# Thirty-two shared tokens instead of sixteen on fetched expert rows, in a two-block transformer kernel

## The chip, the cores and the metric
The kernel runs on one core of one Trainium2 chip. The metric is the device time of one execution in microseconds, the median of several runs. A core has five engines that run their own instruction streams and wait for one another by semaphores: TensorE (PE), VectorE (DVE), ScalarE (ACT), GpSimd (POOL) and SyncE (SP), which here only issues transfers; 16 DMA engines move the data.

## The reference
Two transformer blocks over 512 tokens (16 meta tokens go ahead of them in the first block), float32, model width 1024. The first block has a convolution branch and latent attention, and then this mixture of experts, in which all that the change touches lies:

```python
q = (xb @ wq).reshape(C, HEADS, 2, DK_HALF)
s = einsum('chpd,hpnd->chpn', q, keys)           # 8 heads, two sets of 128 keys
sv, si = top_k(s, 16)                            # per head and half
cand = sv[:, :, 0, :, None] + sv[:, :, 1, None, :]
top_s, sel = top_k(cand.reshape(C, HEADS, 256), 16)
eidx = ...                                       # 16 of 16384 experts per head
g = softmax(top_s)
act = gelu(einsum('chkd,cd->chk', u_tab[eidx], xb))
out = einsum('chkd->cd', (g * act) * v_tab[eidx])
```
So each token picks 8 x 16 = 128 experts, and each expert is a row of 1024 numbers in u and one in v. The second block (sparse latent attention, a recurrent branch, a gated merge) and the last norm follow.

## The kernel before
**Three-part products.** Every large matrix product is done in three matmuls per 128 x 128 tile of weights: high part of the weights by high part of the data, high by low, low by high (lines 524 to 526; 930 to 932 for the spilled ones). ScalarE makes the high part of a weight tile (line 1343), GpSimd or, for every second tile of the experts, VectorE makes the low part (lines 2725 and 1930). A weight tile is 512 KB, SP loads it into a ring of four buffers.

**Two ways to the experts.** The first 144 of the 512 tokens use fetched rows, the other 368 dense products.
For the first 128 tokens (FETCH) a token is a partition: for each of its 128 picks one indirect DMA on GpSimd's queue (line 2851) brings one row of u per partition (512 KB), VectorE multiplies it with the token and sums (line 2383), and later it brings the row of v, which VectorE adds with its weight to a sum in PSUM (line 2403).
For the next EXTRA = 16 tokens, SHARED = 128 / 16 = 8 partitions share a token, each with 16 of its picks: 16 rows of u (line 2388) and 16 of v (line 2395). Their parts are added in a product with a matrix of zeros and ones (token_of, line 984).
The order is in fetch_picks(): 128 u rows, eight v rows, the extra u rows, the other v rows, the extra v rows. Forty-two u rows are taken early, while routing runs. fetch_schedule() spreads the others by weights of 10 and 7 over the dense products up to the fourth V tile of the last group but one (PICKS_AT). GpSimd issues LEAD = 4 picks ahead; a row has one of six buffers (NFETCH) and is fetched when the row six back is used up (lines 2835 on).

For the dense tokens all 16384 experts are multiplied: 16 groups of 1024 experts, each with eight U tiles and eight V tiles. A gate matrix is zero where an expert was not picked. Nine groups (SPILLED) have their U products done early, 72 tiles, beside routing and scatter (lines 926 to 937); ScalarE applies gelu (line 1622), and SP stores the result in DRAM (a_scratch). The other seven have them in the main loop, EXPERTS, a fixed list of 184 products with the V tiles. There VectorE multiplies the activations with the gates (line 2439), ScalarE makes the high part (WTH, line 1665), VectorE the low part (WTL, line 1930), TensorE multiplies with V, and VectorE adds to h (line 2454).

**Scatter.** The gates for the dense tokens are made four tokens (a quad) at a time: VectorE compares an iota with the indices (lines 2330 and 2340), ScalarE scales (line 1595), TensorE multiplies (line 911), ScalarE copies to gs (line 1607). Each 32 tokens (a block) SP writes 2 MB to g_scratch, and a group's gates of 1.5 MB come back from there (gr). The arrays of the dense part are laid out from token 128 on: 384 columns (REST) in twelve blocks (BLOCKS). The first 16 columns belong to tokens on rows; products start at column 16 (EXTRA), and GpSimd blanks the 16 in the first block (gates_blank).
drive_routing() writes out by hand the order of the 72 spilled tiles, routing steps, quads and early picks: three thirds with 15, 14 and 13 tiles beside 128 tokens of scatter each, after 30 tiles ahead of them. The first third begins at step EXTRA // 8 of 16.

## Time and profile before
| | |
|---|---|
| median of 3 runs | 2046.15 us (2045.97 to 2048.5) |
| profiled execution, span from first to last instruction | 2043.7 us |
| outside the span, by the median | 2.4 us |
| busy in the span | PE 2008.1 (98%), DVE 1501.3, ACT 994.2, POOL 1050.2 us |
| moved by DMA | 435.31 MB, mean 213 GB/s |
| chain that ended last | PE 87%, DVE 7%, issue 2%, DMA 1%, ACT 1% |

The profiled execution's own time is given as its span alone; the runs' times lie 2.3 us and more above it. Busy times are added up over a program that goes through stages with different limits, and a matmul counts as busy until its modelled end, though the next has begun; so the stages and the starts are to be read, not only the sums.

### The profile page before, as it was taken

The numbers are of one execution on the slowest core, as the hardware profiler recorded it, in microseconds if no ns is written. First come the engines' busy times: TensorE is split into PE (matmuls) and PEld (weight loads), VectorE is DVE, ScalarE is ACT, GpSimd is POOL, SyncE is SP. The second block draws the span as 40 slices with busy tenths as digits, with TensorE's granted clock in tenths as the row PEclk, the third lists the DMA queues.
The fourth block names the chain that finished last, engine by engine and source line by source line (L and its number), as shares of the span: only waits on it lengthen the run. The fifth ranks groups of instructions, "written<-read, shape, count | busy, mean of one in ns | idle before, by whom it ended". The sixth has DMA issues, their size and how long they took to land.

```text
span 2043.7 us, 31764 instructions
## 1 busy us (share of the span) xinstructions
PE 2008.1 (98%) x11815; PEld 1800.5 (88%) x11815; DVE 1501.3 (73%) x2840; ACT 994.2 (49%) x1825; POOL 1050.2 (51%) x615
## 2 busy tenths in 40 slices
PE   9999999999999999999999999999999999999998
PEld 8746889999999999999999999999877787877787
DVE  6237538979898479999989999997686635067763
ACT  4337433367789743333333333334556652255643
POOL 3213456864445567776766677674334444411242
PEclk9999999999999999999999999999999999999999
DMA  5330225776678899999999999996322223210021
GB/s 206 81 101 12 73 93 162 254 248 227 216 262 285 315 360 373 387 386 374 356 368 353 383 382 392 358 398 225 115 71 93 83 93 103 94 41 32 21 83 62
DMA packets 152855, 435.31 MB, mean 213 GB/s; under 512 B 14464, under 2 KB 62720, under 8 KB 150528
## 3 DMA queue, kind: packets, MB, share of 16 engines
q1 hardware_dynamic: 111232, 282.29, 39.1%
q0 software_dynamic: 41472, 151.01, 19.7%
q8 instruction: 95, 1.56, 0.3%
q14 instruction: 56, 0.46, 0.1%
HBM read 391.28 MB, written 41.97 MB: 212 GB/s over the span
## 4 chain that ended last, share of the span: by engine, by line
PE 87%; DVE 7%; issue 2%; DMA 1%; ACT 1%; POOL 0%; SPq 0%; DVEq 0%; ACTq 0%
PE bank L524 18%; PE bank L526 18%; PE bank L525 18%; PE bank L930 4%; PE bank L932 4%; PE bank L931 4%; PE bank L911 3%; PE bank L1152 2%; PE bank L699 1%; DVE wide L2403 1%; PE wide L1175 1%; PE wide L1163 1%; PE bank L1175 1%; PE bank L793 1%; PE bank L795 1%
## 5 line engine op out<-in xcount | busy, mean ns | idle before, releaser
L2725 POOL TENSOR_TENSOR wl<-wraw,wh 128x1024 fp32r<-128x1024 f32 x272 | 675.0, 2486 | 705.9 <-ACT wh L1343 703.5
L1343 ACT CAST wh<-wraw 128x1024 fp32r<-128x1024 f32 x360 | 375.2, 1045 | 166.7 <-PE bank L526 137.4
L524 PE MATMUL bank<-WTH,wh 128*128 128x368 f32 x1024 | 337.8, 330 | 7.5 <-issue 7.5
L525 PE MATMUL bank<-WTL,wh 128*128 128x368 f32 x1024 | 336.7, 329 | 0.0
L526 PE MATMUL bank<-WTH,wl 128*128 128x368 f32 x1024 | 336.7, 329 | 0.0
L524 PE MATMUL bank<-AXH,wh 128*128 128x368 f32 (+1 forms) x832 | 300.3, 361 | 1.6 <-ACT wh L1343 1.5
L526 PE MATMUL bank<-AXH,wl 128*128 128x368 f32 (+1 forms) x832 | 296.9, 357 | 0.0
L525 PE MATMUL bank<-AXL,wh 128*128 128x368 f32 (+1 forms) x832 | 296.8, 357 | 0.0
L930 PE MATMUL bank<-AXH,wh 128*128 128x368 f32 x576 | 196.1, 340 | 9.3 <-issue 4.8
L524 PEld LDWEIGHTS bank<-WTH,wh 128*128 128x128 f32 x1024 | 192.4, 188 | 10.7 <-issue 10.7
L2851 POOL DMA_INDIRECT fetched<-in_u_rows,diag x144 | 162.5, 1128 | 65.2 <-DVE fetched L2383 39.1
L525 PEld LDWEIGHTS bank<-WTL,wh 128*128 128x128 f32 x1024 | 192.4, 188 | 0.0
L526 PEld LDWEIGHTS bank<-WTH,wl 128*128 128x128 f32 x1024 | 192.4, 188 | 0.0
L932 PE MATMUL bank<-AXH,wl 128*128 128x368 f32 x576 | 190.8, 331 | 0.0
L931 PE MATMUL bank<-AXL,wh 128*128 128x368 f32 x576 | 190.8, 331 | 0.0
L524 PEld LDWEIGHTS bank<-AXH,wh 128*128 128x128 f32 x832 | 156.3, 188 | 20.0 <-ACT wh L1343 4.0
L525 PEld LDWEIGHTS bank<-AXL,wh 128*128 128x128 f32 x832 | 156.3, 188 | 16.2 <-issue 1.7
L2851 POOL DMA_INDIRECT fetched<-in_v_rows,diag x144 | 150.4, 1045 | 38.9 <-issue 31.7
L526 PEld LDWEIGHTS bank<-AXH,wl 128*128 128x128 f32 x832 | 156.3, 188 | 15.1
L2403 DVE SCALAR_TENSOR_TENSOR wide<-fetched,diag,wide 128x1024 f32<-128x1024 f32 x127 | 162.9, 1283 | 7.5 <-DMA fetched<-in_v_rows,diag 3.7
L930 PEld LDWEIGHTS bank<-AXH,wh 128*128 128x128 f32 x576 | 109.4, 190 | 12.9 <-issue 11.9
L1930 DVE TENSOR_TENSOR wl<-wraw,wh 128x1024 fp32r<-128x1024 f32 (+1 forms) x92 | 110.3, 1199 | 4.0 <-ACT wh L1343 1.8
(558 smaller groups left out, 4055.8 us busy)
## 6 DMA issues: line engine op xcount, KB each, us to landing
wraw<-in_wstream SPq DMA_DIRECT2D x360, 512.0 KB
g_scratch<-gs SPq DMA_DIRECT2D x12, 2048.0 KB, 8.4
gr<-g_scratch SPq DMA_DIRECT2D x15, 1536.0 KB
a_scratch<-tmp SPq DMA_DIRECT2D x72, 184.0 KB
tmp<-a_scratch SPq DMA_DIRECT2D x46, 184.0 KB
sq<-a_scratch SPq DMA_DIRECT2D x26, 184.0 KB
shifted<-hc_scratch SPq DMA_DIRECT2D x12, 270.0 KB, 4.8
fetched<-in_u_rows,diag POOLq DMA_INDIRECT x144
```

The lines of the kernel that those rows point to most:

```text
L524: pe.matmul(o, w1, x1, start=n == 0, stop=False)
L525: pe.matmul(o, w1, x2, start=False, stop=False)
L526: m = pe.matmul(o, w2, x1, start=False, stop=n == len(ks) - 1)
L911: mm = pe.matmul(bank[:, i * 128:i * 128 + 128], hots[q % 4][1][:, i, :], hots[q % 4][0][:, i, :], start=True, stop=True, skip_group_check ...
L930: pe.matmul(o, w1s[:, c:c + 128], AXH[:, k, FETCH + EXTRA:S], start=k == 0, stop=False)
L931: pe.matmul(o, w1s[:, c:c + 128], AXL[:, k, FETCH + EXTRA:S], start=False, stop=False)
L932: mm = pe.matmul(o, w2s[:, c:c + 128], AXH[:, k, FETCH + EXTRA:S], start=False, stop=k == KT - 1)
L1343: act.copy(wh[n % NSPLIT][:, :], wraw[n % NRAW][:, :]).then_inc(*w_hi.tell(n))
L1930: return dve.tensor_tensor(lo, src, hi.bitcast(F32), ALU.subtract)
L2403: dve.scalar_tensor_tensor(wide[1][:, :], flat, eweight[:, s:s + 1], wide[1][:, :], ALU.mult, ALU.add).then_inc(*picked.tell(("v", s)))
L2725: return pool.tensor_tensor(lo, src, hi.bitcast(F32), ALU.subtract)
L2851: pool.indirect_dma_start(fetched[buf][:, :], None, u_rows if what in ("u", "u2") else v_rows, bass.IndirectOffsetOnAxis(ap=(eidx if what ...
```

## The change
The part of the fetched rows that partitions share takes 32 tokens instead of 16 (EXTRA = 32), so four partitions (SHARED = 4) share a token, each with 32 picks: 32 extra rows of u and 32 of v. 160 tokens are on rows, and 352 on dense products (DENSE, REST). The arrays of the dense part now begin at the first dense token: products, gelu, gates, parts of WT and the additions go over columns 0 to 352, the DRAM scratch for gates has eleven blocks, and the scatter begins with the second block of the routed tokens (ROUTED = 384 are still routed; the first third's begin is now step 4). Blanking falls away. The small arrays of the shared part no longer fit in diag and have a tile of their own. WTH and WTL keep their size. The 251 picks that fetch_schedule() spreads become 283.

```diff
@@ -42,10 +42,13 @@
 FETCH = 128
-REST = S - FETCH
+EXTRA = 32
+SHARED = 128 // EXTRA
+DENSE = FETCH + EXTRA
+ROUTED = S - FETCH
+REST = S - DENSE
 BLOCKS = REST // 32
-EXTRA = 16
-SHARED = 128 // EXTRA
+LAST_BLOCK = ROUTED // 32 - 1
 EARLY_PICKS, LEAD, NEARLY, NFETCH = 42, 4, 3, 6
@@ -143,7 +146,7 @@
     hdram = nc.dram_tensor("hc_scratch", (4, 128, HCOLS), F32, kind="Internal").ap()
-    adram = nc.dram_tensor("a_scratch", (128, SPILLED * 8, REST - EXTRA), F32, kind="Internal").ap()
+    adram = nc.dram_tensor("a_scratch", (128, SPILLED * 8, REST), F32, kind="Internal").ap()
     edram = nc.dram_tensor("e_scratch", (EXTRA, SHARED, 3, EXTRA), F32, kind="Internal").ap()
@@ -245,8 +248,9 @@
     egate, eact, eweight = diag[:, 1, :], diag[:, 2, :], diag[:, 3, :]
-    shared = diag[:, 4, 0:3 * EXTRA]
-    eidx2, eact2, eweight2, token_of = (diag[:, 4, (3 + x) * EXTRA:(4 + x) * EXTRA] for x in range(4))
+    extra_rows = sb(P, "extra_rows", [128, 7 * EXTRA])
+    shared = extra_rows[:, 0:3 * EXTRA]
+    eidx2, eact2, eweight2, token_of = (extra_rows[:, (3 + x) * EXTRA:(4 + x) * EXTRA] for x in range(4))
     eidx2 = eidx2.bitcast(U32)
@@ -269,7 +273,7 @@
     sm = rb[:, 0:16].rearrange("p (a h) -> p a h", a=2)
-    ijgT = sb(B, "ijgT", [128, 3, REST])
+    ijgT = sb(B, "ijgT", [128, 3, ROUTED])
     B1 = ExitStack()
@@ -285,8 +289,8 @@
     C = ExitStack()
-    WTH = [sb(C, f"WTH{i}", [128, 8, REST], F32R) for i in range(2)]
-    WTL = [sb(C, f"WTL{i}", [128, 8, REST], F32R) for i in range(2)]
+    WTH = [sb(C, f"WTH{i}", [128, 8, ROUTED], F32R)[:, :, 0:REST] for i in range(2)]
+    WTL = [sb(C, f"WTL{i}", [128, 8, ROUTED], F32R)[:, :, 0:REST] for i in range(2)]
     gr = [sb(C, f"gr{i}", [128, BLOCKS, 8 * 32]) for i in range(2)]
...
@@ -553,8 +556,8 @@
         full = lambda name, *freed: (FULL, [name], [freed])
-        later = lambda name, *freed: ([(FETCH + EXTRA, S)], [name], [freed])
-        weighted = lambda name, *freed: ([(EXTRA, REST)], [name], [freed])
+        later = lambda name, *freed: ([(DENSE, S)], [name], [freed])
+        weighted = lambda name, *freed: ([(0, REST)], [name], [freed])
         halves_of = lambda name, *freed: (CH, [(*name, 0), (*name, 1)], [[(s, (*e, j)) for s, e in freed] for j in (0, 1)])
@@ -926,10 +929,10 @@
                             pe.wait_ge(*sig.at(event))
-                    o, c = banks[b][:, EXTRA:REST], k * 128
-                    pe.matmul(o, w1s[:, c:c + 128], AXH[:, k, FETCH + EXTRA:S], start=k == 0, stop=False)
-                    pe.matmul(o, w1s[:, c:c + 128], AXL[:, k, FETCH + EXTRA:S], start=False, stop=False)
-                    mm = pe.matmul(o, w2s[:, c:c + 128], AXH[:, k, FETCH + EXTRA:S], start=False, stop=k == KT - 1)
+                    o, c = banks[b][:, 0:REST], k * 128
+                    pe.matmul(o, w1s[:, c:c + 128], AXH[:, k, DENSE:S], start=k == 0, stop=False)
+                    pe.matmul(o, w1s[:, c:c + 128], AXL[:, k, DENSE:S], start=False, stop=False)
+                    mm = pe.matmul(o, w2s[:, c:c + 128], AXH[:, k, DENSE:S], start=False, stop=k == KT - 1)
                     if k == KT - 1:
...
@@ -1601,7 +1604,7 @@
                 act.wait_ge(*scat_mm.at(q))
-                if blk > 1:
+                if blk > 1 + EXTRA // 32:
                     act.wait_ge(*st_g[blk % 2].at(blk - 2))
@@ -1619,7 +1622,7 @@
                 act.wait_ge(*st_a[n % 3].at(n - 3))
-            act.activation(tmp[n % 3][:, EXTRA:REST], bank_of["spill", n][:, EXTRA:REST],
+            act.activation(tmp[n % 3][:, 0:REST], bank_of["spill", n][:, 0:REST],
                            ACT.Gelu).then_inc(*gelued.tell(("spill", n)))
...
@@ -2824,9 +2827,6 @@
             stream()
-            if spilled[0] == 2:
-                pool.wait_ge(*gemm.at("qp", 7))
-                pool.memset(gs[0][:, :, 0:EXTRA], 0.0).then_inc(*gates_blank.tell("all"))
             if spilled[0] == 14:
@@ -2839,9 +2839,9 @@
                 if row == EARLY_PICKS + NEARLY:
-                    pool.wait_ge(*scat_mm.at(REST // 4 - 1))
+                    pool.wait_ge(*scat_mm.at(ROUTED // 4 - 1))
                     for i in range(2):
-                        pool.wait_ge(*st_g[i].at(BLOCKS - 2 + i))
+                        pool.wait_ge(*st_g[i].at(LAST_BLOCK - 1 + i))
                 if row == 0:
@@ -2964,9 +2964,7 @@
                 sp.wait_ge(*scat_out.at(t0 // 4 + 1))
-                if blk == 0:
-                    sp.wait_ge(*gates_blank.at("all"))
-                sp.dma_start(gdram[:, :, blk, :], gs[blk % 2][:, :, :].rearrange("p (n i) t -> p n (i t)", i=8)).then_inc(*st_g[blk % 2].tell(blk))
+                sp.dma_start(gdram[:, :, blk - EXTRA // 32, :], gs[blk % 2][:, :, :].rearrange("p (n i) t -> p n (i t)", i=8)).then_inc(*st_g[blk % 2].tell(blk))
 
@@ -2975,7 +2973,7 @@
             sp.wait_ge(*gelued.at("spill", n))
-            sp.dma_start(adram[:, n, :], tmp[n % 3][:, EXTRA:REST]).then_inc(*st_a[n % 3].tell(n))
+            sp.dma_start(adram[:, n, :], tmp[n % 3][:, 0:REST]).then_inc(*st_a[n % 3].tell(n))
 
...
```

## Rows read from the trace of the kernel before
**Rows 1.** The page: busy tenths in 40 equal slices of the span.
```profile
PE   9999999999999999999999999999999999999998
...
DMA  5330225776678899999999999996322223210021
```

**Rows 2.** Busy us (and instructions) by engine in four stretches; clock, DMA share, GB/s.
```profile
290.00:435.00 145.00, 143.44 (x877) 139.18 (x875) 111.45 (x456) 56.66 (x81) 108.44 (x50) 1.00 0.63 206
435.00:504.00 69.00, 66.89 (x470) 65.63 (x469) 66.05 (x239) 50.55 (x126) 28.85 (x15) 1.00 0.71 237
504.00:704.00 200.00, 192.81 (x1332) 190.40 (x1331) 171.20 (x361) 171.20 (x422) 101.78 (x55) 0.98 0.75 259
...
736.00:1408.00 672.00, 664.46 (x3975) 661.14 (x3974) 632.85 (x786) 242.28 (x333) 472.18 (x325) 1.00 0.97 370
```

**Rows 3.** Groups by shape: TensorE's matmuls over 368 columns (one line of three).
```profile
L524 PE MATMUL bank<-WTH,wh 128*128 128x368 f32 x1024 | 337.8, 330 | 7.5 <-issue 7.5
...
L930 PE MATMUL bank<-AXH,wh 128*128 128x368 f32 x576 | 196.1, 340 | 9.3 <-issue 4.8 <-ACT ijgT L1587 2.6 <-POOL wl L2725 1.9
...
L524 PE MATMUL bank<-AXH,wh 128*128 128x368 f32 x448 | 147.6, 329 | 0.1
```

**Rows 4.** Timeline of TensorE (start us, us) in two stretches: 264 and 368 columns.
```profile
60.02 0.28 PE L525 MATMUL bank<-XL,wh 128*128 128x264 f32 x1
...
61.71 0.28 PE L524 MATMUL bank<-XH,wh 128*128 128x264 f32 x1
...
1249.81 0.33 PE L524 MATMUL bank<-WTH,wh 128*128 128x368 f32 x1
...
1251.81 0.33 PE L524 MATMUL bank<-WTH,wh 128*128 128x368 f32 x1
```

**Rows 5.** Groups by shape: VectorE, 736 to 1408 us.
```profile
L2403 DVE SCALAR_TENSOR_TENSOR wide<-fetched,diag,wide 128x1024 f32<-128x1024 f32 x127 | 162.9, 1283 | 7.5 <-DMA fetched<-in_v_rows,diag 3.7
...
L1930 DVE TENSOR_TENSOR WTL<-tmp,WTH 128x368 fp32r<-128x368 f32 x69 | 70.4, 1023 | 5.3 <-ACT WTH L1665 3.5
L2454 DVE TENSOR_TENSOR h<-bank,h 128x368 f32<-128x368 f32 x117 | 62.5, 534 | 12.8 <-PE bank L526 11.9 <-issue 0.6
L2439 DVE TENSOR_TENSOR tmp<-tmp,gr 128x384 f32<-128x384 f32 x70 | 52.4, 753 | 5.8 <-ACT tmp L1675 5.6
...
L2388 DVE SCALAR_TENSOR_TENSOR fetched<-fetched,wide 128x1024 f32<-128x1024 f32 x16 | 19.0, 1211 | 0.8 <-DMA fetched<-in_u_rows,diag 0.8
```

**Rows 6.** Timeline of VectorE, then GpSimd, between 1122 and 1140 us.
```profile
1122.99 2.68 DVE L2403 SCALAR_TENSOR_TENSOR wide<-fetched,diag,wide 128x1024 f32<-128x1024 f32 x2 [0.23 <-DMA fetched<-in_v_rows,diag]
1125.58 1.22 DVE L1930 TENSOR_TENSOR wl<-wraw,wh 128x1024 fp32r<-128x1024 f32 x1
...
1128.83 0.53 DVE L1930 TENSOR_TENSOR WTL<-tmp,WTH 128x368 fp32r<-128x368 f32 x1
...
1136.50 3.18 DVE L1930 TENSOR_TENSOR WTL<-tmp,WTH 128x368 fp32r<-128x368 f32 x1
...
1136.86 2.41 POOL L2725 TENSOR_TENSOR wl<-wraw,wh 128x1024 fp32r<-128x1024 f32 x1
```

**Rows 7.** DMA view of 736 to 1408, then GB/s slices and window, 1200 to 1300.
```profile
q0 software_dynamic: 34848, 126.89, 49.2%
q1 hardware_dynamic: 35601, 121.42, 47.8%
...
GB/s 405 415 410 413 408 411 408 413 405 385 356 398 374 329 409 406 382 403 400 387 375 395 352 396 406 406 414 408 399 416 407 408 408 402 331 357 359 384 413 407
...
1200.00:1300.00 100.00, 99.14 (x594) 98.59 (x593) 95.72 (x104) 36.19 (x49) 67.45 (x50) 1.00 1.01 394
```

**Rows 8.** Scatter: a piece of the chain; ScalarE and VectorE groups, 434 to 504 us.
```profile
540.63 1.78 PE bank L911 x16
...
L1595 ACT ACTIVATE hots<-hots,ijgT 128x128 f32<-128x128 f32 x48 | 14.7, 391 | 4.3 <-DVE hots L2340 4.3
...
L2340 DVE TENSOR_TENSOR hots<-wide,ijgT 128x1024 f32<-128x1024 f32 x10 | 11.7, 1207 | 0.0
```

More of the change, by code:

```diff
@@ L420, in build_program @@
     st_e, ld_e = signal("st_e", 16), signal("ld_e", 16)
-    gates_blank = signal("gates_blank")
     ld_row = [signal(f"ld_row{i}", 16) for i in range(NFETCH)]
@@ L470, in hots_at @@
         q = t0 // 4
-        return list(range(q if q == EXTRA // 4 else q + 2, min(q + 4, REST // 4)))
+        return list(range(q if q == EXTRA // 4 else q + 2, min(q + 4, ROUTED // 4)))
     def on_vector(n):
@@ L965, in tensor @@
                     continue
-                product(AXH, AXL, *later(("U", n, i), (wt_lo if n == 0 else gelued, (n, i))), at=EXTRA)
+                product(AXH, AXL, *later(("U", n, i), (wt_lo if n == 0 else gelued, (n, i))))
             else:
                 product(WTH[n % 2], WTL[n % 2], *weighted(("V", n, i), (h_added, ("V", n, i))),
-                        x_ready=wt_ready(n) if i == 0 else None, at=EXTRA)
+                        x_ready=wt_ready(n) if i == 0 else None)
             if product_no[0] == TOKENS_AT:
@@ L1633, in scalar @@
         act.copy(wide[0][:, :].rearrange("p (k d) -> p k d", k=KT), xtok).then_inc(*xtok_out.tell("psum"))
-        act.wait_ge(*scat_mm.at(REST // 4 - 1))
+        act.wait_ge(*scat_mm.at(ROUTED // 4 - 1))
         def final_squares(m):
@@ L1664, in weigh_hi @@
                 act.wait_ge(*gemm.at("V", n - 2, 7))
-            act.copy(WTH[n % 2][:, i, EXTRA:], active(n, i)[:, EXTRA:]).then_inc(*wt_hi.tell((n, i)))
+            act.copy(WTH[n % 2][:, i, :], active(n, i)).then_inc(*wt_hi.tell((n, i)))
         for what, n, i in EXPERTS:
@@ L1674, in scalar @@
                         act.wait_ge(*wt_lo.at(*U_STEPS[j - 5]))
-                    act.activation(active(n, i)[:, EXTRA:], bank_of["U", n, i][:, EXTRA:REST],
+                    act.activation(active(n, i), bank_of["U", n, i][:, 0:REST],
                                    ACT.Gelu).then_inc(*gelued.tell((n, i)))
@@ L2419, in low_part @@
             dve.wait_ge(*wt_hi.at(n, x))
-            minus_high(WTL[n % 2][:, x, EXTRA:], active(n, x)[:, EXTRA:],
-                       WTH[n % 2][:, x, EXTRA:]).then_inc(*wt_lo.tell((n, x)))
+            minus_high(WTL[n % 2][:, x, :], active(n, x),
+                       WTH[n % 2][:, x, :]).then_inc(*wt_lo.tell((n, x)))
         for what, n, i in EXPERTS:
@@ L2441, in vector @@
                     dve.wait_ge(*wt_hi.at(n, x))
-                    minus_high(WTL[n % 2][:, x, EXTRA:], active(n, x)[:, EXTRA:],
-                               WTH[n % 2][:, x, EXTRA:]).then_inc(*wt_lo.tell((n, x)))
+                    minus_high(WTL[n % 2][:, x, :], active(n, x),
+                               WTH[n % 2][:, x, :]).then_inc(*wt_lo.tell((n, x)))
                 if ORDER[n] >= SPILLED and n > 0:
@@ L2453, in vector @@
             dve.wait_ge(*gemm.at("V", n, i))
-            dve.tensor_tensor(hx[i][:, FETCH + EXTRA:S], bank_of["V", n, i][:, EXTRA:REST], hx[i][:, FETCH + EXTRA:S],
+            dve.tensor_tensor(hx[i][:, DENSE:S], bank_of["V", n, i][:, 0:REST], hx[i][:, DENSE:S],
                               ALU.add).then_inc(*h_added.tell(("V", n, i)))
@@ L2999, in sync @@
                 for x in range(2):
-                    sp.wait_ge(*st_g[x].at(BLOCKS - 2 + x))
+                    sp.wait_ge(*st_g[x].at(LAST_BLOCK - 1 + x))
                 for x in range(SPILLED * 8 - 3, SPILLED * 8):
@@ L3008, in sync @@
                     sp.wait_ge(*wt_lo.at(*U_STEPS[j - 5]))
-                sp.dma_start(tmps[j % 5][:, EXTRA:REST], adram[:, loaded[0], :]).then_inc(*ld_a[j % 5].tell(j))
+                sp.dma_start(tmps[j % 5][:, 0:REST], adram[:, loaded[0], :]).then_inc(*ld_a[j % 5].tell(j))
                 loaded[0] += 1
```

## The prediction
> **What bounds the kernel now.** I read the page's slices first. TensorE is at 9 in nearly every slice, and the DMA row is at 9 from the fifteenth slice to the twenty-seventh [rows 1]. The windows by stage say more [rows 2]. From 736 to 1408 us (the stretch in which fetched rows go beside the dense products; "the row stretch" below) PE is busy 664.5 of 672 us, but DVE 632.9 of 672 (94.2%), and the DMA share is 0.97 at 370 GB/s. So TensorE sets the end, with DMA 3% and VectorE 6% behind it. From 290 to 704 us (the spilled first products, routing, scatter) PE has 403.1 of 414 us and DMA is slack (0.63 to 0.75); in 435 to 504 us DVE is as full as PE (66.1 against 66.9 of 69).
>
> How often does a dense matmul leave TensorE? Not every 330 ns, which is the life of one [rows 3], but by starts: with 368 columns 12 steps from 1249.81 to 1251.81, 166.7 ns; with 264 columns 14 steps from 60.02 to 61.71, 120.7 ns [rows 4]. The line between them gives 0.442 ns per column: 16 columns fewer are 7.1 ns by this; at 2.4 GHz (granted clock 1.00 in [rows 2]) a column is 0.417 ns, so 6.7 ns. I take 6.7.
>
> **What the change removes from TensorE.** 1024 + 448 + 576 positions on each of three lines now have 368 columns [rows 3] and get 352: 6144 matmuls x 6.7 ns = 41.2 us, if nothing else binds. By place: 72 spilled tiles x 24 = 1728 (11.6 us, 290 to 704); 8 products before the row stretch (1.3 us); 164 products in it, the schedule's rows being spread over products 8 to 171 (3936 matmuls, 26.4 us); the last 12 (1.9 us).
> Scatter: the first four quads of tokens (16 to 31) go, since these tokens now come from rows. One quad is 4 matmuls of two records, 8 x 111 = 0.89 us (16 records in 1.78 us [rows 8]), so 3.6 us of PE; 1.2 us of DVE each, 4.8 us; on ACT 4 x 0.39 = 1.6 us each and a copy, 6.3 us or more [rows 8]. One scratch write of 2 MB of twelve goes too, and the blanking of 16 columns on POOL, which nothing waited for long.
>
> **The spilled stage, 290 to 704.** 30 tiles before the first scatter: 30 x 24 x 6.7 = 4.8 us; DVE is busy 111 of 145 us there [rows 2], so it follows TensorE and the gain stays. The next 15 tiles lie in the third of the scatter that loses the quads: PE gains 2.4 + 3.6 = 6.0 us, DVE only 4.8, and DVE is the full one (66.1 of 69), so 4.8. The last 27 tiles: 4.3 us of PE; ACT is busy 171 of 200 and DVE 171 of 200; I take 3.4. Sum 13.0. Ends: 17 (all of PE's 15.2 and part of the idle 7 us of 504 to 704) and 6 (VectorE and ScalarE set the pace after 435, and only the first 30 tiles and a little stay). With 1.3 and 1.9 us around the row stretch: **16.2 us** off, 9 to 20.
>
> **The row stretch: what is added.** 16 more u rows and 16 more v rows, each an indirect DMA of 512 KB, a descriptor job on POOL and a DVE operation over 1024 columns. PICKS_AT spreads 283 picks instead of 251 over the same 164 products, 1.97 per heavy product instead of 1.75 (1.38 instead of 1.22 in the others).
> DVE: a v row costs 1.29 us (two in 2.59, from 1122.99 to 1125.58 [rows 6]; 1283 ns each [rows 5]), a u row 1.21. 16 x 1.29 + 16 x 1.21 = 40.0 us. Narrower work: the add to h 534 ns x 16/368 = 23, less its fixed part, 17 ns; the low part of WT uncontended 0.53 us [rows 6], 17 ns; the gate multiply (384 to 352 columns) 46 ns: 80 ns x 117 [rows 5] = 9.4 us. DVE: 632.9 + 40.0 - 9.4 = **663.5 us**.
> DMA: 242 rows, 126.9 MB, and 121.4 MB on the hardware queue [rows 7]. 32 rows x 0.524 = 16.8 MB more; 13 or 14 loads of gates lose 0.131 MB each (1.8) and 68 loads of spilled activations 8 KB each (0.6). With some 0.6 MB of code: 249.0 to **263.4 MB**, 5.8% more in a stretch in which TensorE would ask for 4% less time.
> PE: 656.4 (164 x 24 x 166.7 ns) falls to 630.0.
> POOL: 472 of 672 us now [rows 2]. Even if a descriptor job cost as much as its 2.41 us split of weights [rows 6], 32 of them would make 549: slack stays.
> So TensorE stops being the bound here. The DMA engines need: at 394 GB/s (1200 to 1300 us, share 1.01 [rows 7]) 668.5 us; at the stretch's mean rate carried to a share of 1, 249.0 / (672 x 0.973) = 381 GB/s, 691 us; at the plain mean of 370, 712 us. The more is asked of the engines, the more of the time they are in the state of the fullest 100 us; I go by the middle of the first two, 387 GB/s, 680 us. DVE needs 663.5 us; around 1123 to 1137 it started one operation on the end of the other with no idle time [rows 6], while over 1200 to 1300 us it was busy 95.7% [rows 7], so 664 to 693 us, of which I take 675. The larger one holds: **680 us, 8 more than the 672 of before**. Ends: 664 and 705 (both near full, six row buffers and four weight buffers between them, each waiting for the other a little).
> What queues behind a late row: DVE runs in order, so the add to h and the low part of the next group stand behind it, and PE waits for the bank or for WTL. POOL issues a row only when the buffer six rows back is consumed, so lateness feeds back into the issue.
> One place of contention is in that 663.5: the low part of WT took 3.18 us where POOL's split of weights (2.41 us from 1136.86) ran, and 0.53 us at 1128.83 [rows 6]. The number of splits stays the same, so I leave its sum. The Trainium skill, "SBUF — State Buffer", section "Who interferes with whom", says that a VectorE instruction with two SBUF inputs contends with a GpSimd instruction that reads SBUF; it speaks against the change in that a fuller VectorE meets the splits as often, but with no slack left to absorb it. By that rule at its worst each of the 82 splits that POOL does there (half of 164) would cost VectorE 2.6 us, 213 us in all; by the mean low part of 1.02 us [rows 5] it is 0.5 us on each of 117, 57 us, and these are in the 632.9 already.
> The rest: the tokens operation still writes 1024 columns; the last sum over rows has 32 columns per matmul instead of 16, 0.1 us; the new SBUF rows move addresses only. The waits moved (first scratch write without the blanking, store two blocks back from block 3 on) have the same distance.
>
> **Sum.** On the profiled execution's span of 2043.7 us: -16.2 + 8.0 = -8.2, 2035.5. The median of the runs lies 2.4 above that span, so **2038 us** (-0.4%).
>
> **Rivals.**
> (a) The spilled stage keeps its gain, the row stretch ends at 672 to 684: 2030 to 2042. The forecast. Chance 0.39.
> (b) Slower: the DMA engines in the row stretch. Place: rows arrive late, VectorE stands in front of them, TensorE behind it. It decides below 263.4 / (672 + 16.2) = 383 GB/s: at 381 the stretch is 691 and the total 2049, at 374 it is 704 and the total 2062. For it: the mean over 672 us was 370, with share 0.97 [rows 2]. Against: with only 3.7 us of DVE's idle time put down to v rows [rows 5], rows were hardly late so far. Chance of over 2050 (under 380 GB/s): 0.27.
> (c) DMA has room and VectorE alone binds: 664 to 669, total 2022 to 2027. For: single slices of 2.5 us reach 416 GB/s; against: their run of forty has a mean of 394 [rows 7]. Chance 0.12.
> (d) Gains before 704 are eaten by VectorE and ScalarE (only 6 us stay) and the row stretch takes 680 to 690: within 4 us of no change, 2042 to 2050. Chance 0.18.
> (e) The bytes themselves: the rate never leaves the plain mean of 370 GB/s [rows 2] however much is asked. Then the stretch is 712 us and the total 2070. Chance 0.04.
> The Trainium skill's "HBM Reference", section "Specifications (TRN2)", speaks for a still harder ceiling, an effective 358 GB/s per core: by it 263.4 MB would take 736 us and the total be 2094. The 394 GB/s of [rows 7] exceed it, so for this run on one core I give it nothing of its own.
> That the narrower matmuls save nothing (columns hidden under the weight loads) is excluded by 264 columns leaving every 121 ns [rows 4].
>
> **Numbers.** This kernel's measurement can tell 0.2%, 4.1 us, from no change. Faster than 2042: (a) and (c), 0.51. Within: (d), 0.18. Slower: (b) and (e), 0.31. Range, from (c)'s upper half to (b) with 374 GB/s: 2025 to 2062.
>
> **What would show it.** Spacing of dense matmuls 160 ns (right) or 167 (wrong). Start of the dense products at 691 instead of 704 (13 us), at 698 if (d). In the row stretch PE busy under 97%, DVE 97% or more, DMA share 1.0 at 385 to 395 GB/s; DVE's idle time put down to rows grows from 3.7 us to some 10 if DMA binds (30 or more for (b)), and stays if (c). The stretch's length: 680. The forecast is wrong if TensorE is still over 98% there (then 2005 or less), or if the stretch is over 690.

## The result, and the profile after

The kernel after takes 2062.1 us (median of 4 runs, 2059.72 to 2065.52), 1.008 of before with a 95% interval of 1.0068 to 1.0092: 0.8% **slower**, where 2038 us and 0.4% faster were forecast. Its profiled execution, the longest of the four, has a span of 2063.7 us, 20 us more than before. Lines of the changed code are numbered 3 higher than before (L527 is L524, L1933 is L1930, L2406 is L2403, L2442 is L2439).

Busy us by engine in four stretches of the kernel after (columns as in [rows 2]); the first dense product starts at 693.1 us, the first V product at 726.4, and the last row is added at 1425.4:
```profile
290.00:435.00 145.00, 142.01 (x881) 136.84 (x880) 117.29 (x456) 55.80 (x80) 106.16 (x49) 1.00 0.63 202
435.00:496.00 61.00, 61.00 (x432) 60.46 (x432) 57.62 (x235) 45.53 (x113) 30.49 (x16) 1.00 0.67 221
496.00:693.00 197.00, 187.76 (x1320) 184.97 (x1319) 171.38 (x360) 167.69 (x415) 100.48 (x55) 0.98 0.78 266
728.00:1426.00 698.00, 666.36 (x3964) 654.87 (x3963) 659.39 (x833) 237.59 (x333) 499.50 (x357) 0.98 0.98 377
```
Against [rows 2]: the spilled stage ends 8.5 us earlier (701.6 to 693.1 by the first product of the main loop) and the row stretch is 699.0 us instead of 672.0. At its start the first V product is 7.6 us ahead of before, at its end the last row is 19.4 us behind, and the end of the kernel 20. So everything lost was lost there. PE fell from 98.9% of the stretch to 95.5%, DVE stayed near 94% (94.2 and 94.5), the DMA share rose from 0.97 to 0.98, and the mean granted clock fell from 1.00 to 0.98. No engine is full, which is the puzzle of this case. The chain that ended last says which engine to ask:
```profile
PE 65%; DVE 22%; issue 5%; DMA 5%; ACT 2%; POOL 1%; SPq 0%; DVEq 0%; ACTq 0%
```
Before it was PE 87%, DVE 7%, DMA 1%.

The same stretch cut into pieces of 25 us, of which six (columns as above) show both kinds:
```profile
803.00:828.00 25.00, 23.77 (x144) 22.81 (x143) 24.25 (x37) 7.04 (x10) 20.57 (x16) 1.00 1.02 400
828.00:853.00 25.00, 22.38 (x119) 22.11 (x118) 23.59 (x40) 9.41 (x14) 15.98 (x12) 0.86 1.02 408
853.00:878.00 25.00, 25.00 (x152) 25.00 (x151) 21.62 (x34) 8.56 (x12) 17.88 (x14) 1.00 0.96 372
...
1153.00:1178.00 25.00, 21.43 (x117) 20.52 (x118) 24.00 (x26) 6.96 (x10) 16.82 (x14) 0.93 1.02 399
...
1328.00:1353.00 25.00, 25.00 (x160) 25.00 (x159) 23.08 (x27) 9.15 (x13) 18.44 (x14) 1.00 0.99 369
1353.00:1378.00 25.00, 23.13 (x138) 21.57 (x137) 24.38 (x24) 8.54 (x12) 18.61 (x14) 1.00 1.00 381
```
In 12 of the 28 pieces TensorE is busy 25.00 of 25 and VectorE has 0.2 to 3.4 us of gaps; in the other 16 TensorE has 0.1 to 3.6 us of them, and in 13 of these VectorE is busy 23.3 us or more. The bound changes hands every few tens of microseconds. An average over the stretch shows two engines with slack; the reading that fits is that the length is a sum of local bounds, each piece being paid at the price of whichever engine is slower in it (argued here, not added up piece by piece). Seen from TensorE, the stretch holds 31.6 us in which it was idle, and the clock took some 14 us more (below), 46 us by this estimate.

What a heavy pair of products costs VectorE, by its timeline (start us, us; "x2" are two rows), and GpSimd's splits in the same time:
```profile
1143.42 1.40 DVE L1933 TENSOR_TENSOR WTL<-tmp,WTH 128x352 fp32r<-128x352 f32 x1
1144.74 2.67 DVE L2406 SCALAR_TENSOR_TENSOR wide<-fetched,diag,wide 128x1024 f32<-128x1024 f32 x2
1147.32 1.22 DVE L1933 TENSOR_TENSOR wl<-wraw,wh 128x1024 fp32r<-128x1024 f32 x1
1148.45 0.53 DVE L2442 TENSOR_TENSOR sq<-sq,gr 128x352 f32<-128x352 f32 x1
1148.91 2.67 DVE L2406 SCALAR_TENSOR_TENSOR wide<-fetched,diag,wide 128x1024 f32<-128x1024 f32 x2
1151.49 0.52 DVE L2457 TENSOR_TENSOR h<-bank,h 128x352 f32<-128x352 f32 x1
1151.92 1.40 DVE L1933 TENSOR_TENSOR WTL<-sq,WTH 128x352 fp32r<-128x352 f32 x1
...
1142.03 2.40 POOL L2728 TENSOR_TENSOR wl<-wraw,wh 128x1024 fp32r<-128x1024 f32 x1 [1.17 <-ACT wh L1346]
1150.54 2.40 POOL L2728 TENSOR_TENSOR wl<-wraw,wh 128x1024 fp32r<-128x1024 f32 x1 [1.17 <-ACT wh L1346]
```
From one WTL to the next, 1143.42 to 1151.92, are 8.50 us without any idle time. TensorE's 48 matmuls of the pair need 8.00 us at 166.7 ns. The low part of WT begins at 1151.92 while GpSimd's split runs (1150.54 to 1152.94) and ends at 1153.32, 0.38 us after the split; the 3.18 us one of [rows 6] ends 0.41 us after its split too. It does not run slower beside the split, it waits until the split is over. So it goes all through the stretch: of the 66 WTL and gate multiplies recorded singly that began inside a split, 64 ended 0.37 to 0.40 us after it. Without that wait the pair would be 8.50 - 0.88 = 7.62 us, under TensorE's 8.00. This pair has four rows; before, a heavy pair had 3.5, half a row or 0.65 us less, so about 7.9 us by this estimate: just under TensorE. The trace of before has both sides of that line. From 1211.46 to 1243.46 four pairs took 32.00 us, TensorE's 8.00 each; from 1119.58 to 1153.10, where every second WTL stood still for 3.18 us, four took 33.52, or 8.38 each:
```profile
1119.58 3.18 DVE L1930 TENSOR_TENSOR WTL<-tmp,WTH 128x368 fp32r<-128x368 f32 x1
...
1153.10 3.18 DVE L1930 TENSOR_TENSOR WTL<-sq,WTH 128x368 fp32r<-128x368 f32 x1
...
1211.46 0.99 DVE L1930 TENSOR_TENSOR WTL<-tmp,WTH 128x368 fp32r<-128x368 f32 x1
...
1243.46 0.97 DVE L1930 TENSOR_TENSOR WTL<-sq,WTH 128x368 fp32r<-128x368 f32 x1
```
By these figures the change takes the average heavy pair over the line.

The same operations over the whole stretch (groups by shape):
```profile
L1933 DVE TENSOR_TENSOR WTL<-tmp,WTH 128x352 fp32r<-128x352 f32 x69 | 70.6, 1026 | 5.6 <-ACT WTH L1668 4.1
L2457 DVE TENSOR_TENSOR h<-bank,h 128x352 f32<-128x352 f32 x116 | 60.0, 517 | 3.9 <-PE bank L529 3.6 <-issue 0.2
L2442 DVE TENSOR_TENSOR tmp<-tmp,gr 128x352 f32<-128x352 f32 x69 | 49.3, 719 | 3.8 <-ACT tmp L1678 3.8
...
L2391 DVE SCALAR_TENSOR_TENSOR fetched<-fetched,wide 128x1024 f32<-128x1024 f32 x32 | 38.2, 1212 | 6.3 <-DMA fetched<-in_u_rows,extra_rows 6.3
```
VectorE's wait for TensorE's banks fell from 11.9 us [rows 5] to 3.6, so it no longer arrives early; its waits for late rows rose from 4.7 to 13.5 us (6.3 here, 4.5 and 2.7 at the other rows). WTL and the gate multiply take 0.52 us where no split runs; what they show above that is 0.51 and 0.20 us on average here, and 74 us in the stretch with the other tile (sq) counted in.

### The profile page after: what moved, and what is told of

It is laid out like the page before. It is cut to its first block, busy times and chain, and to the rows that moved or that the text cites. A ratio compares the mean times of both kernels' runs of the same rounds, so it can differ in the third digit from the quotient of the medians.

```text
span 2063.7 us, 31757 instructions
## 1 busy us (share of the span) xinstructions
PE 2001.1 (97%) x11783; PEld 1783.2 (86%) x11783; DVE 1524.9 (74%) x2883; ACT 981.8 (48%) x1805; POOL 1077.8 (52%) x646
## 4 chain that ended last, share of the span: by engine, by line
PE 65%; DVE 22%; issue 5%; DMA 5%; ACT 2%; POOL 1%; SPq 0%; DVEq 0%; ACTq 0%
PE bank L527 11%; PE bank L529 11%; PE bank L528 11%; DVE wide L2406 5%; PE bank L933 4%; PE bank L934 4%; PE bank L935 4%; PE bank L914 3%; DVE WTL L1933 2%; PE bank L1155 2%; DMA fetched<-in_v_rows,diag 1%; DVE wide L2398 1%; DVE fetched L2386 1%; PE bank L702 1%; DVE fetched L2391 1%
## 5 line engine op out<-in xcount | busy, mean ns | idle before, releaser
L527 PE MATMUL bank<-WTH,wh 128*128 128x352 f32 x1024 | 339.3, 331 | 25.9 <-issue 25.8
L529 PE MATMUL bank<-WTH,wl 128*128 128x352 f32 x1024 | 336.2, 328 | 0.0
L528 PE MATMUL bank<-WTL,wh 128*128 128x352 f32 x1024 | 336.1, 328 | 0.0
L527 PE MATMUL bank<-AXH,wh 128*128 128x352 f32 (+1 forms) x832 | 300.9, 362 | 9.4 <-issue 8.3
L529 PE MATMUL bank<-AXH,wl 128*128 128x352 f32 (+1 forms) x832 | 296.0, 356 | 0.0
L528 PE MATMUL bank<-AXL,wh 128*128 128x352 f32 (+1 forms) x832 | 296.0, 356 | 0.0
L527 PEld LDWEIGHTS bank<-WTH,wh 128*128 128x128 f32 x1024 | 195.9, 191 | 34.7 <-issue 34.5
L933 PE MATMUL bank<-AXH,wh 128*128 128x352 f32 x576 | 193.1, 335 | 4.8 <-issue 4.8
L935 PE MATMUL bank<-AXH,wl 128*128 128x352 f32 x576 | 187.8, 326 | 0.0
L934 PE MATMUL bank<-AXL,wh 128*128 128x352 f32 x576 | 187.8, 326 | 0.0
L527 PEld LDWEIGHTS bank<-AXH,wh 128*128 128x128 f32 x832 | 157.0, 189 | 30.4 <-issue 13.5
L2851 POOL DMA_INDIRECT fetched<-in_u_rows,diag x128 | 145.9, 1140 | 67.0 <-DVE fetched L2386 44.0
L2406 DVE SCALAR_TENSOR_TENSOR wide<-fetched,diag,wide 128x1024 f32<-128x1024 f32 x127 | 163.0, 1284 | 10.4 <-DMA fetched<-in_v_rows,diag 4.5
L1668 ACT CAST WTH<-tmp 128x352 fp32r<-128x352 f32 x72 | 35.0, 486 | 207.4 <-DVE tmp L2442 183.3
```

The costliest lines, as they stand in the source:

```text
L527: pe.matmul(o, w1, x1, start=n == 0, stop=False)
L528: pe.matmul(o, w1, x2, start=False, stop=False)
L529: m = pe.matmul(o, w2, x1, start=False, stop=n == len(ks) - 1)
L933: pe.matmul(o, w1s[:, c:c + 128], AXH[:, k, DENSE:S], start=k == 0, stop=False)
L934: pe.matmul(o, w1s[:, c:c + 128], AXL[:, k, DENSE:S], start=False, stop=False)
L935: mm = pe.matmul(o, w2s[:, c:c + 128], AXH[:, k, DENSE:S], start=False, stop=k == KT - 1)
```

## The experiments

Medians of before in the same batches were 2044.7 to 2046.5 us. "Stretch" is the row stretch of that kernel's own trace, from its first V product to its last v row. The kernels e1 to f3 and h3 leave out or repeat a part of the work, so their output is wrong; they are run for their times alone. Diffs are cut to the lines that matter ("...").

**1. Which of the added things costs?** e1 is the changed kernel without the transfers of the added 16 + 16 rows (VectorE works on what lies in the buffers):

```diff
+                if what in ("u2", "v2") and s >= 16:
+                    rows[0] += 1
+                    continue
...
```


> The changed kernel with the transfers of the second sixteen shared rows of u and of v left out (16.8 MB); VectorE still does its 32 operations on them, on what lies in the buffers, so their part of the output is wrong. Theory 1 (the DMA engines hold the row stretch): with 246 MB at 377 GB/s they need 653 us, and the stretch falls from 698 to about 670, where VectorE's 659 us stand: total 2030 to 2038. Theory 2 (VectorE's work holds it, rows come in time): at most 8 us less, 2052 to 2062. Under both the TensorE half-clock stretches of 3.4 us become fewer if its pauses do.

Measured: 2056.0 us (ratio 1.0044, 1.0029 to 1.0059), stretch 694.4 at 356 GB/s. 16.8 MB less bought 4.6 us of stretch. e2 brings these rows but works on one column of each:

```diff
+            cols = 1 if what in ("u2", "v2") and s >= 16 else D
+            flat = fetched[buf][:, 0:cols]
...
```


> The changed kernel with all transfers, but VectorE's operations on the second sixteen shared rows of u and of v cut to one column of 1024 (their part of the output is wrong): about 38 us of VectorE's work less. Theory 1 (DMA holds the row stretch): 263 MB at 377 to 385 GB/s are 683 to 698 us still, total 2047 to 2060. Theory 2 (VectorE holds it): VectorE at 621 us is free, the stretch falls to some 655 to 665 us, total 2022 to 2032.

Measured: 2054.5 (1.0031, 1.0019 to 1.0044), stretch 690.1. e3 had both edits:

> The changed kernel with both left out for the second sixteen shared rows (no transfer, one column on VectorE; their part of the output is wrong), so what is left is the narrower dense work alone. TensorE is the bound again: 41 us of columns and 3.6 us of scatter less than before, of which 37 to 44 are seen: total 2003 to 2010. If the half-clock stretches come from something else than TensorE's pauses, they stay, and the total is 10 us higher.

Measured: 2049.3 (1.0012, 1.0001 to 1.0022), stretch 681.0: no faster than before, some 40 us from what was expected. The design was poor: the 32 rows are two clumps in the schedule, all other products kept their 1.97 rows each, and there the stretch stayed as long. That was the first hint that the length is made locally.

**2. The two halves of the change.** e4 is the kernel before with 32 extra rows of u and of v (they repeat the 16 it has), 368 columns kept:

```diff
-    extra = [("u2", s) for s in range(EXTRA)]
+    extra = [("u2", s) for s in range(2 * EXTRA)]
...
```


> The kernel before with 32 more rows fetched and worked on (the sixteen shared rows of u and of v are each taken twice, so the output is wrong), products at 368 columns as before: the rows' price alone. DMA: 249 + 16.8 = 265.8 MB at 377 GB/s are 705 us in the row stretch instead of 672, total 2079; VectorE: 673 us at the 94.5% of the changed kernel are 712 us, total 2086. If TensorE's idle time in the changed kernel were what decides (a slower TensorE leaves no pauses), it would be under 2070, with fewer half-clock stretches than the changed kernel's seven.

Measured: 2076.2 (1.0148, 1.0129 to 1.0166), stretch 701.9. f1 is the changed kernel with only 16 of the 32 rows of each, the others spread evenly (its sums for the tokens on rows lack half of the shared part):

```diff
-    extra = [("u2", s) for s in range(EXTRA)]
+    extra = [("u2", s) for s in range(16)]
...
```


> The changed kernel with 16 shared rows of u and of v instead of 32 in the list of picks itself (the other half of their part of the output is missing), so that 251 picks are spread evenly again, 1.75 per heavy product: the narrower dense work with the old rows. In e3 the same 32 rows were missing, but in two clumps, and the other products kept 1.97 rows each. Theory 3 (each product has its own limit, set by the rows spread beside it): the stretch falls from 681 to about 655, total 2016 to 2028, with two or three half-clock stretches. Theory 4 (narrower products are worth nothing there, whatever the spread, since DMA and VectorE were full before): the stretch stays at 670 to 680, total 2035 to 2045.

Measured: 2028.1 (0.9917, 0.9901 to 0.9934), stretch 664.2. So narrower products with the old rows give 17 us, and the rows on top of them cost 34 us. With the rows present, the narrower products are worth only 701.9 - 699.0 = 3 us inside the stretch: TensorE is not the bound in most of it. (The 3 us are a low figure: TensorE's clock took more from the changed kernel than from e4, 14 against 3.5 us.)

**3. Transfers or VectorE, without clumps.** As e1 and e2, but on 32 rows spread evenly over the stretch:

```diff
+SPARED = {ROWS[45 + (275 * i + 137) // 32] for i in range(32)}
...
```


> The changed kernel without the transfers of 32 rows spread evenly over the stretch (VectorE works on what lies in the buffers; output wrong): DMA as before the change, VectorE as after. If the DMA engines hold the stretch: 246 MB at 377 GB/s, 655 us, or VectorE's 660, total 2020 to 2028. If VectorE holds it: at 94.5% busy 698 us still, total 2055 to 2062. If both count about alike: 680, 2042 to 2047.

Measured: 2059.4 (1.0076, 1.006 to 1.0093).

> The changed kernel with all transfers, and VectorE's operation on 32 rows spread evenly over the stretch cut to one column (output wrong): VectorE as before the change, DMA as after. If the DMA engines hold the stretch: 263 MB at 377 to 385 GB/s, 684 to 698 us, total 2048 to 2062. If VectorE holds it: 655 to 662 us, total 2019 to 2028. If both count about alike: 680, 2042 to 2047.

Measured: 2051.2 (1.0035, 1.0021 to 1.0049). The row stretch of f2, by engine (columns as above):
```profile
727.00:1420.00 693.00, 661.04 (x3971) 647.32 (x3970) 662.75 (x833) 238.35 (x335) 471.58 (x326) 0.99 0.96 356
```
and of f3:
```profile
726.00:1410.00 684.00, 648.85 (x3975) 635.71 (x3974) 635.15 (x833) 238.29 (x335) 505.30 (x358) 0.99 1.00 386
```
f2 moves 16.8 MB less and keeps 693 us: transfers are not what holds it. f3 has VectorE at 635 us and DMA share at 1.00 and still takes 684, so here it looked as if a DMA limit lay close behind at 386 GB/s. That reading fell with h4 below.

**4. More buffers.** f4 is the change with seven row buffers and LEAD = 5 (WTH and WTL cut to 352 columns make room):

```diff
-EARLY_PICKS, LEAD, NEARLY, NFETCH = 42, 4, 3, 6
+EARLY_PICKS, LEAD, NEARLY, NFETCH = 42, 5, 3, 7
```


> The changed kernel, complete, with a seventh row buffer (in the room that the narrower WTH and WTL leave) and rows issued five picks ahead instead of four. If rows are late because the look-ahead is too short for their 8 to 13 us under load, the stretch falls by 10 us or more, total 2045 to 2053. If it is the engines' throughput or VectorE's work, within 3 us of the changed kernel's 2062.

Measured: 2053.4 (1.0038, 1.0023 to 1.0052), stretch 688.1: 9 us back. VectorE's waits for late rows fell from 13.5 to 5.1 us. It is still slower than before.

**5. Who makes the low parts.** g1 is f4 with every third instead of every second expert tile split on VectorE; h1 is f4 with two of three; h2 does the latter to the kernel before.

```diff
-        return n < 3 or W_EXP + 10 <= n < W_IDX and n % 2 == 1
+        return n < 3 or W_EXP + 10 <= n < W_IDX and n % 3 == 1    # h1, h2: n % 3 != 0
```


> f4 (the changed kernel with seven row buffers) with every third weight tile of the experts split by VectorE instead of every second: some 27 splits of 1.22 us go from VectorE to GpSimd (2.45 us each), 33 us of VectorE's work. If VectorE's work is half of the cause (f3 took 38 us of it away and gained 11), the total is 2042 to 2047, and the DMA engines then hold the stretch at 684. If GpSimd's longer hold on the second input costs VectorE what it saves (up to 2.4 us at each meeting), it is 2050 or more.

Measured: 2092.4 (1.0221, 1.0204 to 1.0238), stretch 725.0: the opposite. VectorE's splits were 33 us less, yet it was busy 695.6 us, 33 more than in f4, by these groups of g1:
```profile
L2442 DVE TENSOR_TENSOR tmp<-tmp,gr 128x352 f32<-128x352 f32 x66 | 75.2, 1143 | 1.9 <-ACT tmp L1678 1.9
L1933 DVE TENSOR_TENSOR WTL<-tmp,WTH 128x352 fp32r<-128x352 f32 x66 | 73.3, 1115 | 4.3 <-ACT WTH L1668 1.8
```
24 more splits on GpSimd (107 instead of 83) took the gate multiply from 0.72 to 1.14 us. This run turned the study from counts of work to meetings with splits.

> f4 (changed kernel, seven buffers) with two of three expert tiles split by VectorE instead of one of two: 27 splits go the other way than in g1. VectorE gets 33 us of own work. If GpSimd's hold costs VectorE 2.4 us at each split (g1: 66 us more of VectorE's busy time for 27), it gains 66 and the total is 2025 to 2035. If the meetings are only 1 us per split (80 us of lengthening over 82 splits in the changed kernel), it gains 27 for 33: 2055 to 2062.

Measured: 2071.6 (1.0124, 1.0107 to 1.0141), stretch 707.1. The gate multiply fell to 0.61 us, but VectorE's own splits brought it to 680.9 us. h2 gave 2055.3 (1.0048, 1.0031 to 1.0065).

> The kernel before with the same edit. TensorE holds it and VectorE is busy 94%: 2040 to 2046 if the hold costs 2.4 us at each split, 2050 to 2060 if 1 us.

So every second tile is the best division of these three. g2 (f4 with 50 early rows) gave 2052.3 (1.0025, 1.0015 to 1.0035): the stretch fell to 676.3, but dense products began at 700.3, so the gain went into the scatter. g3 (g2 with g1's division as well) gave 2090.5 and g4 (the kernel before with g1's division and 50 early rows) 2088.0, where 2030 to 2048 and 2036 to 2046 were expected: more splits on GpSimd cost the kernel before as much.

**6. TensorE alone.** h3 is the change without the rows from the 52nd on: all but two of them are not brought, and VectorE works on one column of each of these.

> The changed kernel without transfers and VectorE operations of all rows from the 52nd on but two (output wrong): TensorE alone in the row stretch. 164 products at 158.3 ns are 623 us, about 630 with the transposes, against 672: total 2046 - 8.5 - 42 = 1996 if the spacing is 158 all through and no half-clock stretch appears, 2013 if half of the products stay at 167 whatever the load.

Measured: 1996.1 (0.9751, 0.9714 to 0.9789); its row stretch:
```profile
724.00:1360.00 636.00, 636.00 (x3954) 635.98 (x3953) 356.90 (x833) 246.40 (x335) 207.71 (x90) 1.00 0.57 194
```
TensorE is busy 636.00 of 636. So 63 us of the 699 are the price of rows beside the products; how its TensorE was spaced is shown in the last section, and moves this figure.

**7. Take the meetings away.** h4 is the change with GpSimd's splits of the expert tiles cut to one column; the low part of these weights is not made, and the products read what an earlier tile left there.

```diff
-minus_high(wl[s][:, :], wraw[r][:, :], wh[s][:, :])
+c = 1 if W_EXP + 10 <= n < W_IDX else 1024
+minus_high(wl[s][:, 0:c], wraw[r][:, 0:c], wh[s][:, 0:c])
```


> The changed kernel with GpSimd's low parts of the expert tiles cut to one column of 1024 (low parts of these weights missing, output off): VectorE's own work, rows and transfers as in the changed kernel, but nothing holds its second input. Its work falls by the 80 us by which the low parts of WT and the gate multiplies are longer than 0.52 us; the DMA limit of 684 stays. If DMA is then the bound: 2045 to 2050. If VectorE's own work or something else were the bound: 2055 to 2062.

Measured: 2019.0 (0.9853, 0.9821 to 0.9885).
```profile
729.00:1384.00 655.00, 654.93 (x3964) 654.65 (x3963) 588.55 (x834) 243.88 (x335) 313.56 (x358) 1.00 1.02 403
```
All the bytes of the change, in 655 us, at **403 GB/s**, with TensorE full: the DMA engines were never the limit. VectorE is down 71 us. But h4 also took 186 us of GpSimd's time away, and GpSimd issues the rows. i2 separates the two: each split becomes three fills of the same tile, which last as long and read nothing.

```diff
+for k, c in enumerate((1024, 1024, 320)):
+    if k:
+        pool.wait_ge(*w_zero.at(n, k - 1))
+    zeroed = pool.memset(wl[s][:, 0:c].bitcast(F32), 0.0)
+    ...
```


> The changed kernel with each of GpSimd's expert splits replaced by three chained fills of the same tile (1024, 1024 and 320 columns, about the 2.4 us that a split took, but nothing is read; the low part of those weights is zero). GpSimd stays as busy as in the change, so rows are issued as late as there, but it reads no SBUF while VectorE works. Theory R (VectorE's operations with two SBUF inputs are held up by GpSimd's reads): the low parts of WT fall from 1.03 to 0.52 us and the gate multiplies from 0.72 to 0.52, VectorE is busy under 605 us in the row stretch, the stretch is 655 to 665 and the total 2019 to 2030, as in h4_short_pool_splits. Rival Q (what h4 took away was GpSimd's time ahead of the row issues): the stretch stays over 685 and the total at 2050 to 2062, with VectorE's waits for late rows as in the change. Rival P (any access of GpSimd, writes too, holds VectorE): the low parts stay near 1.0 us and VectorE near 655 us, the total 2055 or more.

Measured: 2030.9 (0.9934, 0.9917 to 0.9951). Row stretch of i2 by engine, then two VectorE groups in it, then three fills on GpSimd in a row:
```profile
725.00:1390.00 665.00, 644.51 (x3959) 638.93 (x3958) 587.18 (x834) 241.62 (x335) 483.44 (x523) 0.99 1.01 397
```
Its groups:
```profile
L1934 DVE TENSOR_TENSOR WTL<-tmp,WTH 128x352 fp32r<-128x352 f32 x72 | 37.2, 519 | 4.3 <-ACT WTH L1669 3.5
L2443 DVE TENSOR_TENSOR tmp<-tmp,gr 128x352 f32<-128x352 f32 x72 | 37.1, 520 | 8.2 <-ACT tmp L1679 8.1
```
Its timeline:
```profile
1001.20 2.39 POOL L2742 MEMSET wl<- 128x1024 f32 x3 [1.15 <-ACT wh L1347]
```
GpSimd is as busy as in the change (483 against 500 us), yet WTL takes 0.52 us instead of 1.03 and VectorE 587 us instead of 659. The stretch is 665.4: of the 43.6 us between the change and h4, 33.6 are there without GpSimd's reads, and 10.0 more come with its time ahead of the row issues (VectorE waits 28.8 us for late rows in i2, 7.2 in h4). The division is rough, for TensorE's own pace differs. Its matmuls leave every 158.3 or every 166.7 ns (last section); of some 330 sequences of twelve such steps in each stretch, 120 had the shorter spacing in the change, 239 in i2 and only 51 in h4. At 0.10 us a sequence, up to 12 of the 33.6 us can be the spacing, and h4 would lead i2 by up to 19 us more at i2's. By this estimate the reads cost between 22 and 34 us of stretch, and GpSimd's time 10 to 29. Theory R was right about VectorE; the total came 1 us over the range it gave. Q, that it is all GpSimd's time, and P, that fills hold VectorE too, fall. The Trainium skill, "SBUF — State Buffer", section "Who interferes with whom", says that a VectorE instruction with two SBUF inputs contends with a GpSimd instruction that reads SBUF but not with one that only writes it. It also calls the hold on the shared ports an exclusive lock and says that the order of issue decides who is blocked. i2's 0.52 us beside fills, and the end of WTL 0.38 us after the split, agree with it; on the order of issue the traces of before and after agree, by recorded starts, in all but four of the meetings (last section).

i1 is h4's edit on the kernel before:

> The kernel before (16 shared rows, 368 columns) with GpSimd's low parts of the expert tiles cut to one column (the products lack the low part of those weights). It is the partner of h4_short_pool_splits, which had the same cut in the changed kernel: median 2019.0, row stretch 655.4 us at 16 fewer columns. Theory S (the change costs time only because VectorE meets GpSimd's splits in a fuller stretch): with the splits gone TensorE binds both kernels, and 6144 narrower matmuls pay; here the stretch stays at 664 to 672, since TensorE was busy 664.5 of 672 us before, and the total is 2030 to 2044, 12 to 25 us above h4. Rival (the change has a price of its own: more rows, more transfers, whatever the splits do): this kernel comes out at 2019 or lower, so h4's gain is the cut's alone and the change still buys nothing.

Measured: 2034.0 (0.9943, 0.9926 to 0.9959):
```profile
734.00:1394.00 660.00, 660.00 (x3965) 659.97 (x3963) 560.02 (x786) 247.39 (x335) 274.81 (x326) 1.00 0.98 378
```
So the same waits cost VectorE 73 us before the change too (632.9 against 560.0), but the stretch only 12.6 us (672.0 against 659.4); after the change 71 us of them cost 43.6. Both differences hold GpSimd's time too, which i2 parts off for the change alone. Without the splits the change is worth 2034.0 - 2019.0 = 15 us; with them it costs 16. The 15 us are uncertain: h4's four times go from 2008.9 to 2023.5 us, so 10 to 25 against i1's median. The theory that the change has a price of its own falls.

## Why the prediction was wrong

- **VectorE's work: right.** 663.5 us forecast, 659.4 measured. That the waits behind splits would neither grow nor shrink in sum: right (73 and 71 to 74 us).
- **DMA's bytes: right.** 263.44 MB moved from 728 to 1426 us, forecast 263.4.
- **The limit of the row stretch: the step that failed.** "The larger one holds: 680 us", with VectorE's limit between 664 and 693 us, "of which I take 675". Measured 699. f2 shows the end that I should have taken, 662.75 us busy in a stretch of 693 (95.6%), which was in [rows 7] as 95.7%. Behind it is an error of method: I compared the stretch's sums, 663 for VectorE against 630 for TensorE, and took the larger, though [rows 6] held an uncovered pair of products. Per pair VectorE needs 8.50 us where rows are dense and TensorE 8.00; where they are thinner TensorE is the slower. The length is nearer to the sum of the larger ones, plus what the pauses cost, than to the larger of the two sums.
- **The DMA engines as the binding one: wrong cause.** The sum went by 387 GB/s and rival (b) by a break-even of 383 GB/s. 377 was measured, which would look like (b) confirmed near its lower end ("at 374 it is 704 and the total 2062"); that the measured total is that number is chance. h4 moved the same bytes at 403 GB/s. The rate was low because the rows were asked for late: one more buffer (f4) raised it to 382 GB/s, and less of GpSimd's time and freer buffers (h4) to 403. A share of 0.98 is not proof of a limit: it rose to 1.02 when more was asked. The Trainium skill, "HBM Reference", section "Specifications (TRN2)", gives 358 GB/s as a core's share, which the prediction quoted, and says too that a core streaming alone goes well above it, to about 425 GB/s; h4 agrees with the second.
- **The contention was named and then left out.** The prediction had the rule and the 3.18 us row, and said "with no slack left to absorb it", but left the sum as it was. The sum was rightly left; what was missing is that nothing covered it any more. Its "uncontended" 0.53 us at 1128.83 was a meeting too: the WTL began just ahead of a split, which then took 2.78 us. The rival nearest to it, (c), had VectorE alone binding at 664 to 669 us, as if its busy time were its limit. What came true is (c)'s engine at (b)'s price: the same waits, with no cover.
- **6.7 ns for each matmul: wrong in kind.** With 368 columns 166.7 ns; with 352 either 158.3 or again 166.7, so 8.3 ns or nothing. With TensorE full in both, i1 and h4 differ by 4.0 us of stretch (659.4 and 655.4), where 26.4 were promised. f1 got 17 us out of the 41.2 for the whole kernel.
- **The spilled stage: 8.5 us, forecast 13.** Within the ends given (6 to 17), nearer to case (d). A part of it is the spacing: from 290 to 693 us, of 99 sequences of twelve steps 32 had the shorter one and 54 the longer. Which other part gave less was not followed up.
- **TensorE's clock: not foreseen.** In eight of the 28 pieces of 25 us the granted clock was 0.86 to 0.98; the missing parts add up to 14 us of full clock, where before had 1.00 in every piece. e4 had 0.93 in two of its 28 pieces (3.5 us) and was as long, though its matmuls are wider; how much of the 14 us was on the path stays open.
- **What would show it.** "Wrong if the stretch is over 690" came true, as did TensorE under 97% (95.5). VectorE at 97% or more did not (94.5), nor a DMA share of 1.0 at 385 to 395 GB/s (0.98 at 377). VectorE's waits for v rows, the sign for the DMA engines, went from 3.7 only to 4.5 us; with the u rows they rose to 13.5.

## What to carry to other kernels

When two engines are both over 90% busy in a stretch, work out the cost per unit of the loop (here a pair of products: 8.50 against 8.00 us, uncovered operation by operation in the timeline) and sum the larger ones; the larger of two sums is only a lower bound. An operation whose mean is twice its shortest, as WTL's here, may be waiting for something inside its own busy time: find what it ends with, and price it again when the slack that covered it goes. Test a suspected transfer limit by taking away what stands ahead of the issue; a rate near the highest one seen so far is not yet a ceiling.

## What the runs showed of the hardware

**A VectorE operation with two inputs in SBUF stands still behind a GpSimd split.** In the two cases shown (1151.92 us, and 1136.50 us of [rows 6]) it ends 0.38 to 0.41 us after the split; beside fills it is not delayed at all. The hold goes both ways. In the kernel after, 22 WTL began up to 0.08 us ahead of a split; each took its 0.51 or 0.52 us, and the split 2.70 to 2.76 instead of 2.40. One of them:
```profile
1184.23 0.52 DVE L1933 TENSOR_TENSOR WTL<-sq,WTH 128x352 fp32r<-128x352 f32 x1
1184.30 2.70 POOL L2728 TENSOR_TENSOR wl<-wraw,wh 128x1024 fp32r<-128x1024 f32 x1 [2.37 <-ACT wh L1346]
```
Four WTL of the kernel before do not fit that order: at 826.68, 1119.58, 1136.50 and 1153.10 us they are recorded as begun 0.36 to 0.51 us ahead of the split, and yet ended 0.41 or 0.42 us behind it. Why stays open. VectorE's own splits, which have two inputs in SBUF too, kept their 1.22 us in the change; in the pair shown they lie between GpSimd's.

**Two spacings for the same matmul.** Starts of matmuls over 352 columns in the kernel after, 12 steps each (start us, us):
```profile
744.96 0.32 PE L527 MATMUL bank<-WTH,wh 128*128 128x352 f32 x1
...
746.86 0.32 PE L527 MATMUL bank<-WTH,wh 128*128 128x352 f32 x1
...
1109.67 0.33 PE L527 MATMUL bank<-AXH,wh 128*128 128x352 f32 x1
...
1111.67 0.33 PE L527 MATMUL bank<-AXH,wh 128*128 128x352 f32 x1
```
1.90 us for 12 steps is 158.3 ns, 2.00 us is 166.7. Each holds for tens of microseconds and changes at a disturbance of TensorE (a pause, a transpose); in h3, with nothing else binding, it was 167 until 936 us and 158 from 937 on, behind eight short matmuls of another shape. What chooses between them stays open. 368 columns always had 166.7 where nothing held TensorE up. The 352-column kernels with TensorE full also spread more from run to run (h3 1989.3 to 2004.9 us, h4 2008.9 to 2023.5) than i1 with 368 (2033.0 to 2036.3). A spacing that differs between executions would do that, but with one trace of each it is not shown.

**The clock after a pause.** The kernel after, TensorE's first matmul behind a pause, and the window after it:
```profile
833.69 0.63 PE L527 MATMUL bank<-WTH,wh 128*128 128x352 f32 x1 [2.62 <-issue]
```
```profile
836.00:840.00 4.00, 4.00 (x16) 4.00 (x15) 4.00 (x8) 1.03 (x2) 3.67 (x3) 0.51 1.03 416
840.00:844.00 4.00, 4.00 (x26) 4.00 (x25) 3.77 (x7) 1.92 (x3) 3.00 (x4) 1.00 1.03 415
```
After 2.62 us of waiting the matmul takes 0.63 instead of 0.33 us and the granted clock is 0.51, the lower level (1.2 GHz); only 16 matmuls start in 4 us, 26 in the next 4. In the kernel after, all seven pauses of over 2 us were followed within a few us by such a stretch of slow matmuls, so these delays were charged a second time on TensorE. It is no rule: e4 had pauses of 2.54, 3.16 and 3.17 us with none behind them. These two windows also have 415 GB/s.
